# Two more experts move from written-out code into TensorE's loop in a mixture-of-experts stage

## The chip, the cores and the metric

The kernel runs on one core of a Trainium2 chip. The metric is the device time of one execution in microseconds (us), lower is better. It is given as the median of several runs.

## What is computed

Two stacks of two layers each work on 256 tokens of width 1024, all in float32. The first stack mixes tokens (a gated linear recurrence and a latent attention) and then sends every token to 2 of 16 experts; the second has an attention layer and a short convolution with dense feed-forward parts. The change touches only the expert stage, which runs twice, once for each layer of the first stack:

```
def grouped_moe(h, w_router, router_bias, w_gate, w_up, w_down):
    ...
    combine = (jax.nn.one_hot(eidx, N_EXPERTS, dtype=jnp.float32) * w[..., None]).sum(-2)
    y = jnp.zeros(t.shape, jnp.float32)
    for e in range(N_EXPERTS):
        he = jax.nn.silu(t @ w_gate[e]) * (t @ w_up[e])
        y = y + combine[:, e:e + 1] * (he @ w_down[e]).astype(jnp.float32)
```

`w_gate` and `w_up` are 1024 x 512 for each expert, `w_down` is 512 x 1024.

## The kernel before, in words

Everything is written by hand, engine by engine; semaphores are the only order between engines. Weights come from HBM in pieces of 2 MB into a ring of six buffers (`ring`, line 286 issues each load from SyncE's queue). A load into a slot is issued when TensorE has finished the product that used the slot (semaphore `multiplied`), and TensorE waits for `full` of the slot before a product (`arrived`).

In the expert stage the tokens of the 16 experts have been sorted by expert, and each expert works on a window of 88 token columns. Each expert is three products, with one 2 MB piece each: gate (`c_gate`), up (`c_up`) and down (`c_down`). A product is 64 multiplications of a 128 x 64 piece of weights with 88 columns, all recorded at line 395. The order on TensorE is gate 0, up 0, eight transposes (line 884), then for each expert e from 1: gate e, up e, down e-1; at the end down 15. Between them, ScalarE applies the silu to the gate product (line 1373), VectorE multiplies it with the up product (line 2044), and ScalarE copies the down product out (line 1379). ScalarE's, VectorE's and SyncE's programs for this stage stand by themselves and do not change.

TensorE's program has both sides of a branch: if any expert got more than 88 tokens, another version runs (lines 803 to 831). With this case's inputs it does not, and the branch at line 803 jumps over it. In the version that runs, experts 1 to 3 are written out (lines 886 to 889), and a loop (`pe.Fori`, line 890) makes six passes over two experts each (4 to 15). A pass is six products; the ring has six slots, so slots and semaphore values advance by the same amount in every pass.

The lines on which the order of the work rests, before (the first is written out by Python, `Fori` is a loop in the program):

```
for e in range(1, 4):
...
with pe.Fori(0, 6) as i:
    for e in (4, 5):
```

A float32 multiplication of the program becomes four instructions on TensorE (two weight loads and two matmuls; the trace lists them as PEld LDWEIGHTS and PE MATMUL), a transpose becomes two.

Of the kernel before, what the change touches and what calls it, by code (L numbers as in the profile page):

```python
# [117 lines left out]
def stack_program(nc, T, out):  # L118
    ctx = ExitStack()
    with ctx:  # L120
# [154 lines left out]
        def ck(name, l):  # L275
            return CHUNK_OF[name, l]
# [110 lines left out]
        def _(pe):  # L387
            def arrived(c, i=0):
                pe.wait_ge(full[c % RING], i * 16 + 16 * (c // RING + 1 + extra(c)))

            def view(c, t, n):
                return ring[c % RING][:, 0:t * n].rearrange("p (t n) -> p t n", t=t)

            def mm(o, lhsT, rhs, start, stop, **kw):
                return pe.matmul(o, lhsT, rhs, start=start, stop=stop, **kw)  # L395
# [52 lines left out]
            def done(last):  # L448
                last.then_inc(s["multiplied"], 1)
# [14 lines left out]
            def half(q, m, N=S):  # L464
                return q[:, m * N:m * N + N]

            pe.wait_ge(s["const1_in"], 16)
            for l in range(DEPTH):
# [276 lines left out]
                m0 = ck("moe", l)  # L745
# [87 lines left out]
                with pe.Else():  # L833

                    b0 = (NE - 1) * l

                    def c_block(o, w, x, first, last_):

                        for j in range(0, P, CT):
                            ins = mm(o[j:j + CT, :], w[:, j:j + CT], x, first, last_)  # L840
                        return ins

                    def c_features(c, q, e, i):
                        arrived(c, i)
                        w = view(c, KT, 512)
                        for m in range(4):
                            for t in range(KT):
                                if e == 0 and m == 0:
                                    pe.wait_ge(s[("xs_act", "xs_dve")[t % 2]], 4 * l + t // 2 + 1)
                                x = XE[e % 2][:, t, :] if e else XS[:, t, 0:WIN]  # L850
                                last = c_block(q[:, WIN * m:WIN * m + WIN], w[:, t, m * P:m * P + P], x, t == 0, t == KT - 1)
                        done(last)

                    def c_gate(c, e, i=0):
                        if e:
                            pe.wait_ge(s["xe_ready"], i * 2 + (b0 + e))
                            pe.wait_ge(s["sg_ready"], i * 2 + (NE * l + e))
                        c_features(c, PA[:, 0:512], e, i)

                    def c_up(c, e, i=0):  # L860
                        if e:
                            pe.wait_ge(s["he_ready"], i * 2 + (NE * l + e))
                        c_features(c, PA[:, 512:1024], e, i)

                    def c_down(c, e, i=0):

                        arrived(c, i)
                        pe.wait_ge(s["he_ready"], i * 2 + (NE * l + e + 1))
                        if e:
                            pe.wait_ge(s["ys_copied"], i * 2 + (NE * l + e))  # L870
                        w = view(c, 4, 1024)
                        for m in range(8):
                            for t in range(4):
                                o = PB[:, 512 * (m // 4) + WIN * (m % 4):512 * (m // 4) + WIN * (m % 4) + WIN]
                                last = c_block(o, w[:, t, m * P:m * P + P], HEC[e % 2][:, WIN * t:WIN * t + WIN], t == 0, t == 3)
                        done(last)

                    c_gate(m0, 0)
                    c_up(m0 + 1, 0)

                    pe.wait_ge(s["placed_ready"], 2 * l + 2)
                    for k in range(4):
                        for m in range(2):
                            last = pe.transpose(PC[:, S * k + P * m:S * k + P * m + P], PLACED[m][:, k * P:k * P + P], ident)
                    last.then_inc(s["st_turned"], 1)
                    for e in range(1, 4):
                        c_gate(m0 + 3 * e - 1, e)
                        c_up(m0 + 3 * e, e)
                        c_down(m0 + 3 * e + 1, e - 1)
                    with pe.Fori(0, 6) as i:  # L890
                        for e in (4, 5):
                            c = m0 + 3 * e - 1
                            c_gate(c, e, i)
                            c_up(c + 1, e, i)
                            c_down(c + 2, e - 1, i)
                    c_down(m0 + 47, 15)

                    def y_turned(k):
                        if k >= 2:
                            pe.wait_ge(s["yt_act"], 4 * l + k - 1)  # L900
                            pe.wait_ge(s["yt_dve"], 4 * l + k - 1)
                        for t in range(KT):
                            last = pe.transpose((PA, PB)[k % 2][:, t * P:t * P + P], YS[:, t, k * P:k * P + P], ident)  # L903
                        last.then_inc(s["yt_turned"], 1)

                    def scatter(k):
                        pe.wait_ge(s["yt_act"], 4 * l + k + 1)
                        pe.wait_ge(s["yt_dve"], 4 * l + k + 1)
                        for m in range(8):
                            last = mm(half(PC if m < 4 else PD, m % 4), YT[k][:, m * P:m * P + P], COMB[:, k, :],  # L910
                                      k == 0 and m % 2 == 0, False, skip_group_check=True)
                            if k == 3:
                                last.then_inc(s["scattered"], 1)

                    pe.wait_ge(s["ys_copied"], NE * l + NE)
                    pe.wait_ge(s["st_copied"], l + 1)
                    y_turned(0)
                    for k in range(4):
                        if k < 3:
                            y_turned(k + 1)  # L920
                        scatter(k)

                    pe.sem_inc(s["cbc_ready"], 8)
                    pe.sem_inc(s["hp_turned"], 1)
# [1482 lines left out]
```

## Time and profile before

| what | value |
|---|---|
| median of three runs | 1981.04 us (1978.13 to 1981.32) |
| span of the profiled execution | 1974.1 us |
| its own time | not listed apart; the runs' median stands 6.9 us above the span |
| TensorE busy, weight loads busy | 1868.5 us (95%), 1634.1 us (83%) |
| VectorE busy, ScalarE busy | 910.0 us (46%), 371.5 us (19%) |
| read from HBM | 463.29 MB |

The page gives the span of one execution and, for each engine, how long it was busy in it. PE is TensorE's matmuls, PEld its weight loads, DVE VectorE, ACT ScalarE, SP SyncE. Idle time of an engine is put down to what ended it; "issue" means that the profile shows nothing that the engine waited for. The q8 line counts the packets that carry instructions to an engine, q1 those that carry data.

### The profile page before, as it was taken

To read this page: it belongs to the slowest core of one execution; us is meant where nothing else is said; L and a number is where in the kernel's file an instruction comes from. 1 tells how busy PE (TensorE), PEld (TensorE's weight loads), DVE (VectorE), ACT (ScalarE), POOL (GpSimd) and SP (SyncE) were. 2 spreads that over 40 slices of the span, in tenths; PEclk is the share of its full clock that TensorE was granted. 3 is DMA by queue.
4 is the path that set the end of the run, shared out by engine and by line. 5 is a ranking of instruction groups with operands and counts; after the bars stand their busy time and mean duration, and the time that the engine had idled before them with its cause. 6 is when DMAs were issued, how large, how long until landed. Compare 5 with 4: busy or idle time off the path is not lost.

```text
span 1974.1 us, 45667 instructions
## 1 busy us (share of the span) xinstructions
PE 1868.5 (95%) x20976; PEld 1634.1 (83%) x20976; DVE 910.0 (46%) x1566; ACT 371.5 (19%) x691; POOL 25.1 (1%) x24
## 2 busy tenths in 40 slices
PE   6999987989998999997999998999999999999999
PEld 4788776889998788785989997657888998878899
DVE  3868786100003767865100004576567661133365
ACT  3012242100002013242100004154211101021110
POOL 0000200000000000200000000000000000000000
PEclk7999999999999999998999999999999999999999
DMA  9994547699996574543799994211787653445330
GB/s 360 387 386 162 192 165 288 221 359 403 424 415 226 194 269 150 184 185 149 300 382 406 423 406 167 86 43 43 258 295 268 224 200 126 144 128 162 127 118 23
DMA packets 180613, 466.33 MB, mean 236 GB/s; under 512 B 5152, under 2 KB 55680, under 8 KB 172288
## 3 DMA queue, kind: packets, MB, share of 16 engines
q1 hardware_dynamic: 180192, 463.83, 63.3%
q8 instruction: 108, 1.77, 0.4%
q10 hardware_dynamic: 288, 0.52, 0.1%
q14 instruction: 25, 0.20, 0.0%
HBM read 463.29 MB, written 1.05 MB: 235 GB/s over the span
## 4 chain that ended last, share of the span: by engine, by line
PE 87%; DVE 8%; ACT 2%; issue 2%; DMA 1%; SPq 0%; DVEq 0%; ACTq 0%
PE pair L395 85%; DVE AR L1557 1%; DMA ring<-in_ada_w 1%; PE pair L1034 1%; DVE RST L1612 1%; DVE AR L1795 1%; ACT AR L1279 1%; DVE XH L1557 1%; DVE AR L1805 0%; SPq L286 0%; PE pair L903 0%; DVE AR L1809 0%; DVE XH L1796 0%; DVE AR L1849 0%; DVE AR L1787 0%
## 5 line engine op out<-in xcount | busy, mean ns | idle before, releaser
L395 PE MATMUL pair<-XH,ring 128*128 128x256 f32 (+1 forms) x3328 | 751.2, 387 | 19.1 <-ACT XH L1180 17.3
L395 PEld LDWEIGHTS pair<-XH,ring 128*128 128x128 f32 (+1 forms) x3328 | 629.5, 190 | 125.6 <-issue 30.1
L395 PE MATMUL pair<-AR,ring 128*64 128x88 f32 (+2 forms) x14336 | 699.2, 249 | 21.5 <-issue 17.2
L395 PEld LDWEIGHTS pair<-AR,ring 128*64 128x64 f32 (+1 forms) x14336 | 669.3, 139 | 45.4 <-issue 25.7
L2044 DVE TENSOR_TENSOR AR<-AR,pair 128x352 f32<-128x352 f32 x32 | 16.7, 522 | 429.8 <-PE pair L395 429.8
L1557 DVE SCALAR_TENSOR_TENSOR AR<-ring,CACT,AR 128x512 f32<-128x512 f32 x245 | 184.2, 752 | 8.7
L395 PE MATMUL pair<-AR 128*64 128x128 f32 (+5 forms) x1472 | 145.5, 302 | 6.5 <-ACT AR L1446 3.3
L395 PEld LDWEIGHTS pair<-AR 128*64 128x64 f32 (+3 forms) x1472 | 116.1, 152 | 18.5 <-issue 4.2
L2247 DVE SCALAR_TENSOR_TENSOR AR<-pair,VEC,AR 128x255 f32<-128x255 f32 x88 | 41.9, 476 | 96.3 <-ACT AR L1471 96.3
L1379 ACT ACTIVATE AR<-pair 128x704 f32 (+1 forms) x32 | 24.4, 762 | 306.2 <-PE pair L395 306.2
L1471 ACT ACTIVATE AR<-pair,VEC 128x256 f32<-128x256 f32 x88 | 36.6, 466 | 217.8 <-PE pair L395 217.8
L1557 DVE SCALAR_TENSOR_TENSOR XH<-ring,CACT,XH 128x512 f32<-128x512 f32 x91 | 74.2, 815 | 3.2
L395 PE MATMUL pair<-ring,XH 128*128 128x512 f32 (+2 forms) x208 | 65.1, 633 | 5.5 <-DMA ring<-in_ada_w 5.5
L1171 ACT ACTIVATE XH<-XH 128x256 f32<-128x256 f32 x64 | 24.9, 414 | 208.1 <-DVE XH L1659 142.9
L395 PEld LDWEIGHTS pair<-ring,XH 128*128 128x128 f32 (+1 forms) x208 | 30.6, 181 | 34.0 <-issue 25.8
L1567 DVE TENSOR_TENSOR MOD<-pair,VEC 128x4 f32<-128x4 f32 x52 | 7.0, 159 | 111.8 <-PE pair L395 111.7
L395 PEld LDWEIGHTS pair<-CS,AR 128*128 128x128 f32 x312 | 42.3, 208 | 13.7 <-issue 7.3
L395 PE MATMUL pair<-CS,AR 128*128 128x1 f32 x312 | 41.2, 258 | 4.8 <-DVE AR L1557 4.8
L2249 DVE SCALAR_TENSOR_TENSOR AR<-pair,VEC,AR 128x255 f32<-128x255 f32 x88 | 42.5, 483 | 3.1
L1373 ACT ACTIVATE AR<-pair 128x352 f32<-128x352 f32 x32 | 14.9, 464 | 134.6 <-PE pair L395 134.6
L395 PE MATMUL pair<-XH 128*128 128x512 f32 x64 | 31.4, 653 | 7.0 <-DVE XH L1986 7.0
L395 PE MATMUL pair<-XH,CS 128*128 128x256 f32 (+2 forms) x80 | 23.7, 430 | 12.5 <-ACT XH L1171 11.0
(268 smaller groups left out, 1193.3 us busy)
## 6 DMA issues: line engine op xcount, KB each, us to landing
ring<-in_ada_w SPq DMA_DIRECT2D x48, 2048.0 KB, 12.9
ring<-in_w_gate SPq DMA_DIRECT2D x32, 2048.0 KB, 11.2
ring<-in_w_up SPq DMA_DIRECT2D x32, 2048.0 KB, 11.3
ring<-in_w_down SPq DMA_DIRECT2D x32, 2048.0 KB, 11.9
ring<-in_ffn_w_up SPq DMA_DIRECT2D x44, 1024.0 KB, 7.6
ring<-in_w_in SPq DMA_DIRECT2D x18, 2048.0 KB, 15.0
ring<-in_ffn_w_down SPq DMA_DIRECT2D x8, 2048.0 KB, 8.1
ring<-in_sc_w_in SPq DMA_DIRECT2D x6, 2048.0 KB, 8.0
```

Source lines behind the costliest of these rows:

```text
L395: return pe.matmul(o, lhsT, rhs, start=start, stop=stop, **kw)
L1034: last = pe.transpose(PC[:, m * P:m * P + P], pr[:, m * P:m * P + P], ident)
L1171: A(Q[:, t, :], X[:, t, :], ACT.Square).then_inc(s["squares_ready"], 1)
L1279: ins = A(pr[:, h * nk:h * nk + nk], o[:, h * nk:h * nk + nk], ACT.Exp, scale=float(DQK ** -0.5), bias=NM[u % 2][:, h:h + 1], accum_out=RS ...
L1379: A(YS[:, :, bass.ds(first, WIN)].rearrange("p (b t) n -> p b t n", b=2), PB.rearrange("p (b n) -> p b n", b=2)[:, :, 0:4 * WIN].rearrange ...
L1471: A(tmp[:, h, 0:N], bank(b0 + h)[:, 0:N], ACT.Copy, scale=w1).then_inc(s["cv_mid"], 1)
L1557: ins = V.scalar_tensor_tensor(acc, w[:, t, :], cs, acc, ALU.mult, ALU.add)
L1612: link(V.reciprocal(r, r))
L1795: V.tensor_tensor((blk(5), blk(7))[n % 2], blk(0), EE, ALU.mult)
L2044: V.tensor_tensor(HEC[e % 2], SGC, PA[:, 512:512 + 4 * WIN], ALU.mult).then_inc(s["he_ready"], 1)
L2247: link(V.scalar_tensor_tensor(t3[:, :, 1:S], x3[:, :, 0:S - 1], VEC[:, wc:wc + 1], t3[:, :, 1:S], ALU.mult, ALU.add))
L2249: V.scalar_tensor_tensor(t3[:, :, 0:S - 1], x3[:, :, 1:S], VEC[:, wc + 88:wc + 89], t3[:, :, 0:S - 1], ALU.mult, ALU.add).then_inc(s["cv_c ...
```

## The change

Only expert 1 is written out; the loop makes seven passes over two experts each (2 to 15).

```
@@ -883,12 +883,11 @@
                     last.then_inc(s["st_turned"], 1)
-                    for e in range(1, 4):
-                        c_gate(m0 + 3 * e - 1, e)
-                        c_up(m0 + 3 * e, e)
-                        c_down(m0 + 3 * e + 1, e - 1)
-                    with pe.Fori(0, 6) as i:
-                        for e in (4, 5):
+                    c_gate(m0 + 2, 1)
+                    c_up(m0 + 3, 1)
+                    c_down(m0 + 4, 0)
+                    with pe.Fori(0, 7) as i:
+                        for e in (2, 3):
                             c = m0 + 3 * e - 1
                             c_gate(c, e, i)
                             c_up(c + 1, e, i)
                             c_down(c + 2, e - 1, i)
```

TensorE's program in the first layer before, from the last written-out expert (up 3, down 2) to the loop's first product. Names in brackets are the semaphores waited for; `slot3_full` means that the weights of ring slot 3 have landed; a wait for several semaphores takes an instruction of its own.

```order
L395 MATMUL pair<-AR,ring 64x88 [waits slot0_full,sg_ready,xe_ready]
L395 MATMUL pair<-AR,ring 64x88 x63
L395 MATMUL pair<-AR,ring 64x88 [waits slot1_full,he_ready]
L395 MATMUL pair<-AR,ring 64x88 x63
L395 MATMUL pair<-AR,ring 64x88 [waits ys_copied,he_ready,slot2_full]
L395 MATMUL pair<-AR,ring 64x88 x63
L890 UNCONDITIONAL_BRANCH
L890 ISA
L389 ISA [waits sg_ready,xe_ready]
L395 MATMUL pair<-AR,ring 64x88 [waits slot3_full]
```

The same place of the changed program: the loop follows the first written-out expert (gate 1, up 1, down 0).

```order
L395 MATMUL pair<-AR,ring 64x88 [waits slot0_full,sg_ready,xe_ready]
L395 MATMUL pair<-AR,ring 64x88 x63
L395 MATMUL pair<-AR,ring 64x88 [waits slot1_full,he_ready]
L395 MATMUL pair<-AR,ring 64x88 x63
L395 MATMUL pair<-AR,ring 64x88 [waits he_ready,slot2_full]
L395 MATMUL pair<-AR,ring 64x88 x63
L889 UNCONDITIONAL_BRANCH
L889 ISA
L389 ISA [waits sg_ready,xe_ready]
L395 MATMUL pair<-AR,ring 64x88 [waits slot3_full]
```

Twelve rows less lie between the transposes and the loop: six products of 64 multiplications, each with a wait. The loop keeps its length and its slots.

## Rows read from the trace of the kernel before

**Rows 1.** The page's head, busy time and chain.
```profile
span 1974.1 us, 45667 instructions
...
PE 1868.5 (95%) x20976; PEld 1634.1 (83%) x20976; DVE 910.0 (46%) x1566; ACT 371.5 (19%) x691; POOL 25.1 (1%) x24
...
PE 87%; DVE 8%; ACT 2%; issue 2%; DMA 1%; SPq 0%; DVEq 0%; ACTq 0%
```
**Rows 2.** Windows of line 395: length; PE, PEld busy; clock, DMA share, GB/s.
```profile
422.33:460.42 38.09, 34.67 (x900) 34.15 (x897) 1.00 0.96 360
460.42:601.26 140.84, 140.71 (x3711) 140.54 (x3706) 1.00 1.02 417
1001.41:1040.34 38.93, 35.60 (x902) 34.62 (x904) 1.00 0.98 376
1040.34:1181.28 140.94, 140.80 (x3712) 140.60 (x3708) 1.00 1.02 415
```
**Rows 3.** TensorE's timeline: start, length, instructions, [idle before <-releaser]; both layers.
```profile
390.83 10.12 PE L395 MATMUL pair<-AR,ring 128*64 128x88 f32 x255 [2.16 <-issue]
...
432.28 9.92 PE L395 MATMUL pair<-AR,ring 128*64 128x88 f32 x254 [1.58 <-issue]
443.20 5.07 PE L395 MATMUL pair<-AR,ring 128*64 128x88 f32 x127 [1.00 <-issue]
449.10 152.04 PE L395 MATMUL pair<-AR,ring 128*64 128x88 f32 x4003 [0.83 <-issue]
...
1006.64 10.27 PE L395 MATMUL pair<-AR,ring 128*64 128x88 f32 x255 [0.49 <-issue]
1017.31 9.87 PE L395 MATMUL pair<-AR,ring 128*64 128x88 f32 x255 [0.40 <-issue]
1028.36 5.07 PE L395 MATMUL pair<-AR,ring 128*64 128x88 f32 x127 [1.18 <-issue]
1034.50 146.64 PE L395 MATMUL pair<-AR,ring 128*64 128x88 f32 x3850 [1.07 <-issue]
...
1034.50 0.49 PEld L395 LDWEIGHTS pair<-AR,ring 128*64 128x64 f32 x10 [1.25 <-issue]
1035.22 145.74 PEld L395 LDWEIGHTS pair<-AR,ring 128*64 128x64 f32 x3840 [0.22 <-issue]
```
**Rows 4.** DMA: packets, MB, share; whole run, then 380:460.4, 455:460.4, 480:600, 1040.3:1064, 1064:1069.
```profile
q8 instruction: 108, 1.77, 0.4%
...
q8 instruction: 14, 0.23, 1.1%
ring<-in_w_gate SPq DMA_DIRECT2D x4, 2048.0 KB, 9.8
...
q1 hardware_dynamic: 246, 1.73, 87.9%
q8 instruction: 1, 0.02, 1.1%
...
q1 hardware_dynamic: 8419, 50.05, 101.5%
q14 instruction: 1, 0.01, 0.0%
ring<-in_w_gate SPq DMA_DIRECT2D x6, 2048.0 KB, 11.9
...
q1 hardware_dynamic: 1261, 9.80, 101.4%
...
q8 instruction: 1, 0.02, 1.4%
```
**Rows 5.** TensorE's sequencer: branch at line 803, the loop's branch (890): ns min/median/max.
```profile
L803 PEldq COMPARE_BRANCH  x2: 3834/3840/3846, 351.4 to 935.1; - x2
...
L890 PEldq COMPARE_BRANCH  x12: 76/208/243, 454.6 to 1180.3; - x12
```
**Rows 6.** Timeline: TensorE before and behind the first stage; a window after an idle time.
```profile
342.39 15.84 PE L395 MATMUL pair<-XH 128*128 128x512 f32 x32 [3.51 <-DVE XH L1986]
...
632.96 7.27 PE L395 MATMUL pair<-XH,ring 128*128 128x256 f32 x25 [3.54 <-ACT XH L1180]
...
339.40:346.00 6.60, 3.61 (x5) 1.60 (x6) 6.13 (x23) 0.00 (x0) 0.00 (x0) 0.50 0.01 1
```

## The prediction

> **What bounds the kernel now.** I read the page's first parts [rows 1]: TensorE is busy for 95% of a span of 1974.1 us, and the chain of waits is 87% TensorE, so what shortens TensorE's idle time shortens the kernel. I then looked at the two expert stages in windows, since the edit lies there alone. The windows [rows 2] show two regimes. From the end of the sixth gate product on (460.42 and 1040.34 us), 29 products take 140.84 and 140.94 us: 4.86 us each, with TensorE busy all the time. In the seven products before that, the first pass of the loop, the same work takes 38.09 and 38.93 us, 5.44 and 5.56 us each.
>
> Next: what ends those idle times? The TensorE timeline [rows 3] shows gaps of 0.4 to 2.2 us whose releaser is "issue": nothing waited for that the profile shows, so neither a weight's arrival nor another engine. The counts between gaps are the clue. One float32 product is two matmul and two weight-load instructions, so a row of 127 or 128 matmuls is 256 instructions and a row of 255 is 512: every gap lies a multiple of 256 instructions behind the last. The DMA view agrees [rows 4]: the page counts 108 packets on the instruction queue, of 16 KB each (1.77 MB over 108), 256 instructions of 64 bytes. In 380 to 460.4 us, 14 of them arrive, one every 5.74 us; in 480 to 600 us none does, while TensorE repeats the loop. So code that TensorE has not run before comes at 5.74 us a block and is executed at 4.8 us a block; a loop's later passes cost no fetch. That is what limits the first experts.
>
> **The change.** It moves six products a layer (experts 2 and 3) from code run once into the loop. The same 14,336 matmul records of this form run, in the same order, with the same waits; ScalarE, VectorE and the weights' queue are untouched, and no wait is added. What is removed is six blocks of cold code a layer, 12 in all. In the order rows, 384 multiplications and their six separate waits go: 384 x 4 + 6 = 1542 instructions a layer, six blocks and six instructions.
>
> *Gain, first reckoning.* The first pass of the loop is cold before; in the new kernel these products belong to passes two and three. At the warm rate seven products take 34.0 us, so the stretch loses 38.09 - 34.0 = 4.1 us in layer 0 and 38.93 - 34.0 = 4.9 us in layer 1 [rows 2]: 9.0 us. *Second reckoning.* Twelve blocks times (5.74 - 4.81) us, 4.81 being the warm time of 256 instructions (six products, 1549 instructions, in 29.1 us): 11.2 us. *Lower bound.* Only the printed gaps of the last six cold blocks: 1.58 + 1.00 + 0.83 in layer 0 and 0.49 + 0.40 + 1.18 + 1.07 in layer 1 [rows 3], 6.5 us. I take 10.0, between the reckonings and nearer the one that measures the stretch itself, and give 0.5 us back: at the end of layer 1's loop the next block may not have been fetched yet (below). Net 9.5 us.
>
> *Edits costed at nothing.* One more return of the loop a layer: returns take 208 ns (median) on the sequencer [rows 5], and TensorE's weight loads pause for 0.22 us behind one [rows 3]; its queue of issued work covers the rest, since passes with a return last as long as the average above. If the cover went, two returns would cost 0.4 us. *Weights.* A slot's load is issued when its product ends and is needed five products later, 24 us. The gate weights' loads land after 9.8 us (median) in a mostly cold stretch and after 11.9 us in a warm one whose middle lies 25 products later [rows 4]: some 0.08 us more with each product. Six more warm products add about 0.5 us to a landing that has 12 us of cover. *After the stage.* The next layer's first projection waits 3.54 us for ScalarE's scaled rows, not for weights [rows 6]; the chain in between is serial and simply starts earlier. So what is gained in the stage stays.
>
> The sum: 1974.1 - 9.5 = 1964.6 us of span. The median of the three runs, 1981.04, stands 6.9 us above the span; I take that as unchanged: **1971.5 us**. This case alone gives 1968 to 1976 (6.5 to 11.2 us of gain and 1.6 us of scatter, half the spread of the runs).
>
> **A hazard: where the loop falls on the blocks.** In layer 1 of the old kernel, TensorE enters a block at 1034.50 us and loads ten weights before the loop returns [rows 3]: 10 + 10 instructions, an add and the branch, 22. The loop is 384 x 4 + 12 = 1548 instructions long, so it begins 10 instructions into a block, and touches seven. Two cold sections precede it and each is six instructions over whole blocks shorter, so it will begin 12 earlier: two instructions before a block's end. It then ends 10 into a block and touches **eight**. In layer 0 it begins 59 into a block (a block begins at 449.10 us, the loop ends 256 + 72 instructions later), later 53, and touches seven either way. How many blocks does TensorE keep? The trace shows eight at least: layer 0's seven and the one behind it, fetched between 455 and 460.4 us [rows 4], with all later passes free of fetches; and 108 packets are just what the executed blocks need, each once. Nothing shows nine. The block ahead is asked for when a block is entered. In layer 1 this request, 22 instructions before the return, was not made in pass one: no packet from 1040.3 to 1064 us, but one from 1064 to 1069 us, behind pass two [rows 4]. So whether it is made in so short a tail is open. At 19 ns an instruction (4.86 us over 256) and 0.21 us for the branch, the tail lasted 0.63 us, and will last 0.40 us. If 0.63 us was just about enough, 0.40 us is not. That speaks for eight blocks that stay. A page of the Trainium skill, "Runtime: NRT & Kernel Launch", section "Instruction fetch mechanics", gives TensorE's instruction memory as 128 KiB, refilled first in, first out in blocks of 16 KiB, which is eight. By it the loop would just fit, and a ninth block would push out the first.
>
> **Rivals.** *B, a ninth block: slower.* In layer 1 the block behind the loop is fetched at each pass and takes the place of the loop's first block; each of six returns then jumps to a block that is not there. The price stands at the jump over the other branch: 3.84 us on the sequencer with the weights' queue quiet [rows 5]; in the full stage rather the 5.74 us of a block. Less about 0.7 us of issued work, TensorE idles 3.1 to 5.0 us; behind an idle of 3.51 us the granted clock stood at 0.50 (1.2 GHz) for the next 6.6 us [rows 6], which costs up to 3 us more. Six returns: 19 to 48 us, less 9.5: 1990 to 2019 us, middle 2004. It decides once the request is made in 10 instructions and the memory holds only eight. For it: the request of pass two; against: that of pass one. The same section of the Trainium skill says that a taken branch out of the window of held blocks forces a fetch before execution goes on; the jump's 3.84 us agrees. *C, the same, and everything is dropped:* the missed jump empties the memory, so each return also waits about 5.7 us for the second block, of which the first holds only two instructions, and pays 0.93 us for each of the other six: 11.3 us x 6 = 68 us over B, 2072 us (2045 to 2090). *D, no change:* the slow start belongs to the stage, not to cold code, and the six products lose as much wherever they stand: 1981 us. The regular 256 speaks against it.
>
> **Chances.** A, all blocks stay: 0.62. B 0.20, C 0.13, D 0.05. The range reaches from A's low end, 1967, into B to 2016, with most of A (0.58), D and most of B (0.17): 0.80. A measurement of this kernel can tell about 0.2% (4 us) from no change; A lies beyond that but for its edge. Faster 0.62, same 0.06, slower 0.32.
>
> **What would show it.** Instruction packets fall from 108 to 96. In both layers the gaps end with the third expert's products, near 422 and 1001 us, and passes two to seven have no packet but perhaps one. The stage from the first gate product to the end of the transposes is 4 to 6 us shorter in each layer. If layer 1 is instead longer, with gaps of 3 us and more every 29.1 us and a count of 102 or more packets, B holds; with over 130, C. If the gaps stay in the twelfth to seventeenth product, my account of cold code is wrong.

## The result, and the profile after

| | before | changed |
|---|---|---|
| median | 1979.59 us (4 runs, 1972.12 to 1981.32) | 2019.68 us (4 runs, 2018.03 to 2027.48) |
| span of the profiled run | 1974.1 us | 2017.0 us (its own time 2018.76 us) |

The ratio of the changed kernel to the one before is 1.0222, 95% interval 1.0194 to 1.025: it is slower by about 44 us (the medians of the table differ by 40.1 us). The forecast was 1971.5 us, faster, and the time lies above the range's upper end, 2016 us.

The head of the page of the changed kernel, its chain and its instruction queue, which answer to [rows 1] and [rows 4]:

```profile
span 2017.0 us, 45680 instructions
...
PE 1880.1 (93%) x20976; PEld 1643.3 (81%) x20976; DVE 910.1 (45%) x1566; ACT 371.3 (18%) x691; POOL 25.1 (1%) x24
...
q8 instruction: 123, 2.02, 0.4%
...
PE 85%; DVE 8%; issue 3%; ACT 2%; DMA 1%; SPq 0%; DVEq 0%; ACTq 0%
```

The same 20,976 matmuls run, but 123 instruction packets arrive where 96 were expected (a packet is a block of 256 instructions). "issue" has gone from 2% to 3% of the chain.

Where the time went shows in windows from an expert stage's first gate product to the end of its last down product (length; busy time of PE, PEld, DVE, ACT, POOL; granted clock, DMA share, GB/s). Of the kernel before, the two layers:

```profile
358.16:607.25 249.09, 237.09 (x6153) 234.78 (x6152) 16.95 (x32) 21.16 (x33) 0.00 (x0) 1.00 0.97 384
...
942.10:1187.30 245.20, 237.54 (x6153) 235.12 (x6152) 16.95 (x32) 21.17 (x33) 0.00 (x0) 1.00 0.98 390
```

Of the changed kernel, the same two, and 12 us inside the second:

```profile
359.99:602.18 242.19, 236.32 (x6153) 234.49 (x6152) 16.94 (x32) 21.13 (x33) 0.00 (x0) 1.00 0.98 394
937.12:1230.63 293.51, 247.43 (x6153) 243.09 (x6152) 16.95 (x32) 21.15 (x33) 0.00 (x0) 0.94 0.88 342
1030.00:1042.00 12.00, 4.97 (x82) 4.97 (x84) 0.00 (x0) 0.00 (x0) 0.00 (x0) 0.57 0.42 168
```

Layer 0 gained 6.9 us (249.09 to 242.19), as hoped. Layer 1 lost 48.3 us. The difference, 41.4 us, is the whole of the span's 42.9 us but for 1.5 us. TensorE's timeline in layer 1 (start, length, instructions, idle time before) shows how, against [rows 3]:

```profile
996.49 29.34 PE L395 MATMUL pair<-AR,ring 128*64 128x88 f32 x768 [0.56 <-issue]
1037.03 16.63 PE L395 MATMUL pair<-AR,ring 128*64 128x88 f32 x382 [11.20 <-issue]
...
1070.83 29.34 PE L395 MATMUL pair<-AR,ring 128*64 128x88 f32 x768 [0.39 <-issue]
1111.47 21.72 PE L395 MATMUL pair<-AR,ring 128*64 128x88 f32 x509 [11.31 <-issue]
...
1145.55 29.34 PE L395 MATMUL pair<-AR,ring 128*64 128x88 f32 x768 [0.56 <-issue]
1185.59 22.51 PE L395 MATMUL pair<-AR,ring 128*64 128x88 f32 x509 [10.70 <-issue]
...
1230.17 0.46 PE L395 MATMUL pair<-AR,ring 128*64 128x88 f32 x6 [1.28 <-issue]
```

Passes two, four and six run in 29.34 us without a stop. Behind each of them TensorE stands for about 11 us, and the pass that follows has gaps every 256 instructions again. Call such a pass cold (its code is being fetched) and a pass without a fetch warm. The loop's branch on the sequencer (least, median, most ns; its longest was 0.24 us in [rows 5]) and the instruction packets in the windows 997:1025 (none, so no row), 1025:1070, 1099:1144 and 1174:1230 say the same:

```profile
L889 PEldq COMPARE_BRANCH  x14: 76/222/8085, 420.5 to 1222.7; - x14
...
q8 instruction: 9, 0.15, 1.5%
...
q8 instruction: 9, 0.15, 1.5%
...
q8 instruction: 10, 0.16, 1.4%
```

Three of the branches took 7.2, 7.6 and 8.1 us. Each time nine blocks were fetched: the ninth, behind the loop, and then all eight of the loop anew (the tenth packet of the last window is the ninth block once more, when the loop is left). 96 + 3 x 9 = 123 packets, the count of the page. That is the count of the mechanism that the prediction priced as rival C, at every second return instead of every one.

Nine packets don't say how the other seven blocks were lost. Either the missed return drops everything, or nothing is dropped and each block that is fetched takes the place of the oldest one: the ninth pushes out the first, the first then pushes out the second just before it is needed, and so on round the loop. Both give nine packets for each miss, and no run here separates them. Where the text below says "emptied", it means that all eight had to be fetched again.

### The profile page after: what moved, and what is told of

Same layout as the page of the kernel before. It is cut to its first block, busy times and chain, and to the rows that moved or that the text cites. A ratio compares the mean times of both kernels' runs of the same rounds, so it can differ in the third digit from the quotient of the medians.

```text
span 2017.0 us, 45680 instructions
## 1 busy us (share of the span) xinstructions
PE 1880.1 (93%) x20976; PEld 1643.3 (81%) x20976; DVE 910.1 (45%) x1566; ACT 371.3 (18%) x691; POOL 25.1 (1%) x24
## 4 chain that ended last, share of the span: by engine, by line
PE 85%; DVE 8%; issue 3%; ACT 2%; DMA 1%; SPq 0%; DVEq 0%; ACTq 0%
PE pair L395 84%; DVE AR L1556 1%; DMA ring<-in_ada_w 1%; PE pair L1033 1%; DVE RST L1611 1%; DVE AR L1794 1%; ACT AR L1278 1%; DVE XH L1556 1%; DVE AR L1804 0%; PE pair L902 0%; SPq L286 0%; DVE AR L1808 0%; DVE XH L1795 0%; DVE AR L1848 0%; DVE AR L1786 0%
## 5 line engine op out<-in xcount | busy, mean ns | idle before, releaser
L395 PE MATMUL pair<-AR,ring 128*64 128x88 f32 (+2 forms) x14336 | 707.1, 250 | 53.9 <-issue 49.5
L395 PEld LDWEIGHTS pair<-AR,ring 128*64 128x64 f32 (+1 forms) x14336 | 676.1, 141 | 78.8 <-issue 59.2
L2043 DVE TENSOR_TENSOR AR<-AR,pair 128x352 f32<-128x352 f32 x32 | 16.7, 521 | 468.2 <-PE pair L395 468.2
```

The lines of the kernel that those rows point to most:

```text
L2043: V.tensor_tensor(HEC[e % 2], SGC, PA[:, 512:512 + 4 * WIN], ALU.mult).then_inc(s["he_ready"], 1)
```

## Experiments

The theory after the result: the memory for TensorE's instructions holds eight blocks; the loop of layer 1 touches eight; when the block behind it is asked for, the first goes, and the next return finds it missing, after which all eight are fetched again. The branch side for overfull experts, which never runs, gives a clean tool for this. Multiplications put into it are never executed and only shift the addresses of what follows, four instructions each. "Tail" is the number of the loop's instructions in the last block that it touches.

```
                     for _ in range((n0, n1)[l]):
                         mm(PA[0:CT, 0:WIN], ident[:, 0:CT], XS[:, 0, 0:WIN], True, True)
                     gate(m0, 0, wait=False)
```

### e1: the changed kernel, layer 1's loop back on seven blocks

```
+                    for _ in range((0, 2)[l]):
+                        mm(PA[0:CT, 0:WIN], ident[:, 0:CT], XS[:, 0, 0:WIN], True, True)
                     gate(m0, 0, wait=False)
```

> The changed kernel with two multiplications added for layer 1 in the branch side that never runs: no executed instruction differs, only the addresses of what follows shift by 7, so layer 1's loop begins 5 instructions into a block and touches seven blocks instead of eight. Theory T (a loop that touches eight blocks loses them when the ninth is asked for): no block is fetched twice, 96 or 97 instruction packets, no branch over 0.3 us in the loop, layer 1's expert stage 4 to 6 us shorter than in the kernel before, time 1968 to 1973 us. Rival R1 (the seven-pass loop itself is dear, wherever it lies) and rival R2 (layer 1's weights or clock are what slows it): as the changed kernel, 2016 to 2024 us with 123 packets.

Measured: 1966.22 us (6 runs, 1964.12 to 1971.4) against 1975.4 us of the kernel before on the same chip; ratio 0.9953, interval 0.9935 to 0.9971. Its instruction queue, its loop branch and its two stages:

```profile
q8 instruction: 96, 1.57, 0.3%
...
L891 PEldq COMPARE_BRANCH  x14: 76/208/243, 420.9 to 1175.4; - x14
...
360.56:602.58 242.02, 236.14 (x6153) 234.50 (x6152) 16.93 (x32) 21.13 (x33) 0.00 (x0) 1.00 0.98 394
940.86:1182.30 241.44, 236.30 (x6153) 234.64 (x6152) 16.93 (x32) 21.14 (x33) 0.00 (x0) 1.00 0.98 395
```

Two multiplications that never run take 2019.7 us to 1966.2 us, below both kernels. The seven-pass loop is not dear in itself, nor are layer 1's weights or its clock: R1 and R2 fall. The stages are 7.1 and 3.8 us shorter than in the profile of before.

### e2: the kernel before, layer 1's loop moved onto eight blocks

The same edit with (0, 61) in the kernel before.

> The kernel before with 61 multiplications added for layer 1 in the branch side that never runs: addresses behind it shift by 243, so layer 1's six-pass loop begins 3 instructions before a block's end and touches eight blocks, tail 9 instructions. Nothing executed differs. T: of five returns, those behind a warm pass (the second and the fourth) find their block gone; two emptyings of nine packets each, 126 packets or one to two more, two branches of 6 to 9 us, 2 x 17 to 20 us more: 2013 to 2020 us. R1 and R2: no change, 1978 to 1982 us.

Measured: 2016.15 us (4 runs), ratio to the kernel before 1.0211, interval 1.0187 to 1.0236. 126 packets, 96 + 12 + 2 x 9. Its timeline in layer 1:

```profile
1043.26 29.34 PE L395 MATMUL pair<-AR,ring 128*64 128x88 f32 x768 [0.54 <-issue]
1083.48 21.99 PE L395 MATMUL pair<-AR,ring 128*64 128x88 f32 x510 [10.88 <-issue]
...
1117.48 29.34 PE L395 MATMUL pair<-AR,ring 128*64 128x88 f32 x768 [0.54 <-issue]
1158.70 27.10 PE L395 MATMUL pair<-AR,ring 128*64 128x88 f32 x637 [11.88 <-issue]
```

That is within the expected 2013 to 2020 us. So the old program, with not one executed instruction changed, is as slow as the changed one when its loop lies 13 instructions differently against the blocks. The 40.8 us are 20.4 us for each of two emptyings.

### e3: both layers on eight blocks

With (50, 14) in the changed kernel.

> The changed kernel with 50 and 14 multiplications in the branch sides that never run, so that both layers' loops touch eight blocks (tails of 9 and 8 instructions). T: layer 0 behaves as layer 1 does, three long branches in each layer, about 150 packets, 2019 + 55 = 2066 to 2080 us. If only something of layer 1 (its weights, its clock, the longer stage) made the long branches, layer 0 stays as it is: 2016 to 2024 us.

Measured, one run: 2053.57 us and 142 packets. Its loop branch and its instruction queue:

```profile
L891 PEldq COMPARE_BRANCH  x14: 79/237/7866, 419.7 to 1258.4; - x14
...
q8 instruction: 142, 2.33, 0.5%
```

Layer 0's loop now had three long branches (7.0, 7.4 and 7.9 us), which settles that nothing of layer 1 is needed. Layer 1, with a tail of 8, had two instead of three: it ran two warm passes behind each cold one. So there were five emptyings instead of six, and the time lies 12 us under the expected range.

### e4: a tail of one instruction

With (0, 62).

> The changed kernel with layer 1's loop shifted by 247: it touches eight blocks, but of the last only one instruction, the branch itself. T1 (the ninth block is asked for as soon as the eighth is entered): as the changed kernel, three long branches, 2012 to 2024 us. T2 (the request needs some instructions or some 0.3 us of running in the block, as I had argued for ten): no request, no long branch, 96 packets, 1968 to 1973 us.

Measured, one run: 1974.08 us, 96 packets. The loop touches eight blocks and all stay, in all seven passes:

```profile
1003.44 175.08 PE L395 MATMUL pair<-AR,ring 128*64 128x88 f32 x4608 [1.24 <-issue]
...
1185.69 0.29 PE L395 MATMUL pair<-AR,ring 128*64 128x88 f32 x1 [1.08 <-issue]
```

So eight blocks can be held, and the harm comes from the request for the ninth. That request is not made at once when the block is entered. Its cost when it comes late shows too: behind the loop TensorE has to wait for that block (1.08 us). The single run stands 8 us over e1's median and 1 us above the range expected; its first passes had larger gaps (up to 1.76 us), which one run can't separate from chance.

### e5: tails of 5 and 6

With (49, 14), and one transpose more in layer 1's side that never runs.

> The changed kernel with instructions added only in the sides that never run, so that both layers' loops touch eight blocks, the last with 5 instructions in layer 0 and 6 in layer 1. So far a tail of 1 never asked for the ninth block, tails of 8, 9 and 10 did after one or two warm passes. If a short time in the block decides (T2), 5 and 6 lie below it or near it: no or rarer long branches, 96 to 114 packets, 1966 to 1995 us. If any tail over the bare branch does it (T1), three long branches in both layers, about 150 packets and 2050 to 2070 us.

Measured, one run: 2036.88 us, 133 packets. Layer 0 (tail 5) had three long branches, layer 1 (tail 6) one, behind the fourth warm pass in a row. Neither forecast of the time or of the packets was met. T2 in its first form is refuted: five instructions were enough in all three warm passes of layer 0. But six were enough in only one of four in layer 1, and eight in two of four in e3, while the tail of one never was. So in warm passes the length of a short tail doesn't settle it alone; what else does is open.

### e6: a tail of 58

The first multiplication of expert 3's gate product is repeated twelve times in layer 1's loop.

```
                                 x = XE[e % 2][:, t, :] if e else XS[:, t, 0:WIN]
+                                if l == 1 and e == 3 and m == 0 and t == 0 and q is PA_GATE:
+                                    for _ in range(12):
+                                        mm(q[0:CT, 0:WIN], w[:, 0, 0:CT], x, True, True)
```

> The changed kernel with twelve multiplications of expert 3's first gate tile repeated in each pass of layer 1's loop (the same result is written again; 0.9 us a pass, 6.4 us in all, and the loop is 1596 instructions long). It touches eight blocks with a tail of 58 instructions. T2: the tail is long enough in a cold pass too, so the ninth block is asked for in every pass and each of six returns finds its block gone: six branches of 6 to 9 us, 96 + 54 = 150 packets, 1966 + 6.4 + 6 x 17.8 = 2079 us (2060 to 2095). If instead the memory can be emptied only every second pass for another reason (rival: a pass that fetched everything must be followed by one that does not), three long branches and 2026 us.

Measured, one run: 2029.04 us, 123 packets, three long branches, as the rival said. Behind a cold pass even 58 instructions did not bring the request. But in layer 0, tails of 72 and 66 had brought it in the cold first pass, so a longer time and a rule of alternation (the rival in the expectation above) were both left.

### e8: a tail of 97, and 57 in layer 0

As e6 with 24 repeats, and (62, 0) in the side that never runs.

> As e6, with 24 multiplications repeated in each pass of layer 1's loop (1.8 us a pass, 12.7 us in all; 1644 instructions, eight blocks touched, tail of 97), and 62 multiplications in layer 0's side that never runs, which leave layer 0's loop on seven blocks with a tail of 57. Time theory (behind a cold pass the request merely comes later, some 1 us after the block is entered; tails of 66 and 72 in layer 0 were long enough, 58 in e6 was not): layer 1 asks in every pass, six long branches, 150 packets, 1966 + 12.7 + 6 x 17.8 = 2085 us; layer 0 with its 57 asks only in the second pass, near 451 us instead of 423, at no cost. Alternation theory (an emptied memory that has just been filled asks for nothing at its last block, however long the tail): three long branches, 123 packets, 1966 + 12.7 + 53 = 2032 us.

Measured, one run: 2079.05 us, 150 packets, six long branches of 5.3 to 6.7 us. The timeline around the first and the second of them:

```profile
1004.03 2.04 PE L395 MATMUL pair<-AR,ring 128*64 128x88 f32 x48 [0.70 <-issue]
1012.34 0.56 PE L395 MATMUL pair<-AR,ring 128*64 128x88 f32 x4 [6.27 <-issue]
1017.61 33.40 PE L395 MATMUL pair<-AR,ring 128*64 128x88 f32 x764 [4.71 <-issue]
1052.25 2.04 PE L395 MATMUL pair<-AR,ring 128*64 128x88 f32 x48 [1.25 <-issue]
1059.94 0.56 PE L395 MATMUL pair<-AR,ring 128*64 128x88 f32 x4 [5.64 <-issue]
1063.84 32.51 PE L395 MATMUL pair<-AR,ring 128*64 128x88 f32 x764 [3.33 <-issue]
```

48 matmuls run in the last block (its tail of 97), then TensorE waits 6.27 us for the loop's first block, runs the few instructions that it holds, and waits 4.71 us for the second. This happens behind every pass: the alternation theory falls. Layer 0's packet came in the second pass, at 454 us, not in the first, at 423 us, as the time theory says. With the weights' loads at full rate, a cold pass thus made no request in a tail of 58 instructions and did in one of 66. That this isn't a limit in instructions shows in e7.

### e7: an eighth of the weights' bytes

Why does cold code come at 5.74 us a block? The kernel of e1, with shorter loads in SyncE's loop:

```
-                        put(c, rows(T["w_gate"], i * 2 + (2 + j)), (8, 512), i * 6)
+                        put(c, rows(T["w_gate"], i * 2 + (2 + j))[:, :, 0:64], (8, 64), i * 6)
...
-                        put(c + 2, expert(T["w_down"], i * 2 + (1 + j), 4), (4, 1024), i * 6)
+                        put(c + 2, expert(T["w_down"], i * 2 + (1 + j), 4)[:, :, 0:128], (4, 128), i * 6)
```

> The kernel of e1 in which the loads issued inside SyncE's loop bring only an eighth of each weight piece (64 or 128 columns of each row); TensorE multiplies with what the slots hold from before, so the experts' results are not the reference's, but its instructions are the same. If cold code is slow because its packets queue with the weights' packets (theory Q), blocks then come about every 3.3 to 3.9 us, faster than the 4.8 us in which one is executed, the gaps of the first pass vanish, and the time is 1966 less 8 to 14 us, 1952 to 1958 us. If a block's fetch takes 5.7 us whatever else moves (rival), the gaps stay and the time is 1964 to 1969 us.

Measured, one run: 1953.93 us. TensorE's timeline in layer 0 and both stages:

```profile
370.99 218.64 PE L395 MATMUL pair<-AR,ring 128*64 128x88 f32 x5760
...
360.11:595.75 235.64, 234.59 (x6153) 234.00 (x6152) 16.94 (x32) 21.13 (x33) 0.00 (x0) 1.00 0.32 94
930.48:1166.21 235.73, 234.69 (x6153) 234.04 (x6152) 16.95 (x32) 21.14 (x33) 0.00 (x0) 1.00 0.32 93
```

Not one gap is left from the transposes to the end of the loop, with the same 96 packets. So cold code is slow here only while the weights' bytes move at the full rate. (That a block then takes 3.3 to 3.9 us, as expected, can't be read: TensorE is the slower one, and the blocks come at its pace.) Where the instruction packets lose the time, in the DMA engines or in front of them, one run with fewer bytes doesn't say. What is left of that cost in e1 is 242.02 - 235.64 = 6.4 us in layer 0 and 241.44 - 235.73 = 5.7 us in layer 1.

This run also shows what e6 and e8 left open. Layer 1's tail is 17, as in e1, and pass one is cold, returning at 984.4 us. In e1 the same pass made no request (no packet from its return at 1000.6 us until 1033 us, behind pass two). Here it did; the packet of the block behind starts in the window 984:985, and none comes in 985:1013:

```profile
q8 instruction: 1, 0.02, 9.1%
```

What differs is when the tail's own block had landed: 3.2 us before the return here, 1.4 us in e1. In all the traces, cold passes whose last block landed 1.2 to 1.8 us before the return made no request. Those at 2.6 to 2.8 us (e8's tail of 97) and at 3.2 us (e7) did. Around 1.9 to 2.0 us it went either way: tails of 66 and 72 did, e8's 57 at 2.0 us and two of e6's passes at 1.9 did not. In a warm pass all blocks have been there for over 20 us. So the request seems to need the block to have been held for about 2 us, and not a number of instructions; that is read from the traces and no run tested it by itself.

The cases together:

| kernel | tails, layer 0 / 1 (* loop on seven blocks) | long branches | time, us |
|---|---|---|---|
| e1 | 66* / 17* | 0 | 1966.22 |
| e4 | 66* / 1 | 0 | 1974.08 |
| e2 | 72* / 9 | 2 | 2016.15 |
| changed | 66* / 10 | 3 | 2019.68 |
| e6 | 66* / 58 | 3 | 2029.04 (6.4 of it the repeats) |
| e5 | 5 / 6 | 4 | 2036.88 |
| e3 | 9 / 8 | 5 | 2053.57 |
| e8 | 57* / 97 | 6 | 2079.05 (12.7 of it the repeats) |

Less the repeats and e1's 1966.2, a long branch costs here 53.5/3 = 17.8 (changed), 56.4/3 = 18.8 (e6), 70.7/4 = 17.7 (e5), 87.4/5 = 17.5 (e3) and 100.2/6 = 16.7 us (e8); e2, against the kernel before, gave 20.4 us. These runs are from several chips, on which the kernel before took 1972.0 to 1979.6 us, and four of them are single runs, so 17 to 20 us is as close as they say.

## Why the prediction was wrong

- **Cold code, right.** The gaps every 256 instructions are missing blocks, and twelve blocks less are worth what the sum said: 9.5 us predicted, 1975.4 - 1966.2 = 9.2 us measured in e1, where no emptying interferes. That it agrees to 0.3 us is luck: the interval of e1's ratio spans 6 to 13 us. By stage, one profile against another, it was 7.1 and 3.8 us, not 4.1 and 4.9.
- **The count of the blocks, right.** Layer 1's loop did come to lie on eight blocks, layer 0's on seven, and it was layer 1 alone that lost.
- **"If 0.63 us was just about enough, 0.40 us is not": the step that failed.** It read one limit out of two observations, no request behind pass one and a request behind pass two, and took the time in the tail for the cause. But pass one was cold and pass two warm. In pass one the tail's block had landed only 1.3 us before the return, and the same tail of 22 instructions made its request in pass two, when it had been there for 30 us. So the missing request of pass one said nothing about a shorter tail in a warm pass. With 10 instructions the request came in all three warm passes that could show it, each time with nine packets and 10.7 to 11.3 us of standstill. The trace of before had no shorter tail in a warm pass to say so. Case A's 0.62 rested on this step, against a request that I had seen made.
- **Rivals B and C, by their terms.** B (one block refetched) never happened. What C priced did: all eight blocks come anew. Whether they are dropped at once or pushed out one after another is open, as said above; by the second reading, B's own start, a ninth block in the place of the first, already leads to C's count. C's price was (2072 - 1971.5)/6 = 16.8 us a return and was measured as 17.8, but its parts did not come as priced. By the windows of the changed kernel and of e1, layer 1's stage is 293.51 - 241.44 = 52.1 us longer, 17.4 us for each of three. Of this 11.1 us is the standstill (priced at 8.8 to 10.7 us). TensorE's busy time grew by (247.43 - 236.30)/3 = 3.7 us. The rest, 2.6 us, is gaps in the cold pass, which had been priced at 5.6 us. That the sum comes so near is in part luck. The number of returns was off too, three for six: a cold pass did not ask for the ninth block, so the pass behind it was warm, and so on in turn. C with three returns would have given 2022 us.
- **Clock.** The fall that B priced is there: 0.57 of full in the window of the first long wait, against 1.00 in that stage before. The 82 matmuls of that window take 4.97 us, against 3.13 us at the pace of a warm pass (768 in 29.34 us): 1.8 us lost, within the "up to 3 us". The window behind this price [rows 6] was read wrongly: of its 6.6 us the first 3 are the idle time itself, and TensorE ran in 3.6 us of it.
- **Costed at nothing, right.** The added return costs nothing by itself (e1: 208 ns median), and in the stages of e1 no wait of TensorE is put down to a weight's arrival. That the stage's gain is kept to the end, the medians support (9.2 us) and the profiles leave open: e1's, of its slowest run, has the stages 10.9 us shorter and the span only 4.5 us.
- **The 0.5 us given back** for the block behind the loop: e4 shows this wait as 1.08 us at a tail of 1, and the changed kernel has it too, 1.28 us before the last six matmuls of down 15 (the row at 1230.17 us), since its seventh pass was cold and had made no request.
- **Slips that change nothing.** The stretches of [rows 2] called the first pass are seven products, the six of pass one and a warm one of pass two. Of the 14,336 matmuls 12,288 are in the expert stages. A's range is given as 1968 in one place and 1967 in the other, and leaves out the 0.5 us.

## What to carry to other kernels

A loop in a program should fit into what the engine holds of its instructions, counted in whole blocks that it touches, with one block to spare. Here TensorE holds eight blocks of 256 instructions. A loop of 1548 never lost its blocks when it touched seven; of those that touched eight, only the one with a single instruction in the last block kept them. Whether it does depends on everything in front of it, code of a branch that never runs included, so count the loop's offset whenever code ahead of it changes, and shift it with instructions that don't execute. Where a mechanism is priced at plus 50 us and its trigger is known from one yes and one no, give the yes its weight: the two observations may differ in more than the one thing that the argument uses.

## What the runs showed of the hardware that I had not expected

- A return to a block that is no longer held costs 5.3 to 8.1 us on the sequencer in this stage, against 3.84 us for the jump in [rows 5], and all eight blocks are fetched again although only the first should have been missing. Together with the cold pass and the clock that is 17 to 20 us.
- The request for the next block is not tied to entering a block alone. In a warm pass it was never made with one instruction left before the return, and in 14 of 19 passes with five to ten (all 11 with 5, 9 or 10, one of four with 6, two of four with 8). In a cold pass it went with how long the last block had been there: no request up to 1.8 us, always one from 2.6 us on, and either near 2 us. Under the full load of weights that took 66 instructions or more; with light loads 17 were enough (e7).
- Fetching code is slowed by the data that move beside it. With the DMA engines busy to 0.98, code run for the first time costs TensorE 6 us in eleven products; at 0.32 there is no gap left (e7, one run).
